# The SSD state product as three fp32r products of rounded parts and remainders

### What is the reference?

```python
cb = jnp.einsum('bclgn,bcsgn->bclsg', cc, bc)
y_diag = jnp.einsum('bclsgj,bcsgjp->bclgjp', cb[..., None] * decay, xc)
decay_states = jnp.exp(a_cs[:, :, -1:] - a_cs)
states = jnp.einsum('bclgn,bclgjp->bcgjpn', bc, xc * decay_states[..., None])
...
def step(h, inp):
    st, dec = inp
    h_new = h * dec[..., None, None] + st
    return h_new, h
...
y_off = jnp.einsum('bclgn,bcgjpn->bclgjp', cc, prev) * jnp.exp(a_cs)[..., None]
```

### What does the change do?

The state product takes four tiles in place of two, and three fp32r matmuls in place of one fp32 matmul. ScalarE writes b_nat_hi in bc_out, ahead of its copy to b_nat_cb, and xdt_decayed_hi in a new part, decayed_hi. VectorE writes both remainders, b_nat_lo and xdt_decayed_lo, in a new part, decayed_lo, whose place is one slot behind decayed_cb. TensorE waits for the two remainders. Once, ahead of the SSD steps, the negated copy of the cumulated decay is gone and a subtraction stands for the addition.

```diff
@@ -105,8 +105,8 @@
 SSD_STAGES = (
     ("PE", "x_and_bc", 1), ("PE", "products", 4), ("ACT", "load_decay", -7),
     ("ACT", "load_start_decay", 4), ("ACT", "bc_out", 1), ("ACT", "start_decay", 5),
-    ("ACT", "squares", 7), ("ACT", "clamp_0", -3), ("ACT", "clamp_1", -2), ("ACT", "decay", -1), ("DVE", "x_dt", 2),
-    ("DVE", "decayed_cb", 3), ("DVE", "new_state", 5), ("DVE", "gated_y", 5), ("POOL", "mask_cb", 0),
+    ("ACT", "squares", 7), ("ACT", "decayed_hi", 3), ("ACT", "clamp_0", -3), ("ACT", "clamp_1", -2), ("ACT", "decay", -1), ("DVE", "x_dt", 2),
+    ("DVE", "decayed_cb", 3), ("DVE", "decayed_lo", 4), ("DVE", "new_state", 5), ("DVE", "gated_y", 5), ("POOL", "mask_cb", 0),
     ("POOL", "x_skip_term", 1), ("POOL", "sum_tiles", 1))
 RIDES = {}
 
@@ -212,6 +212,10 @@
         st = sb("state", [P, SEQ], 178)
         yo = sb("y_off", [P, SEQ], 180)
         bncb = sb("b_nat_cb", [P, 2 * P], 182)
+        b_hi = sb("b_nat_hi", [P, P], 183.5, F32R)
+        b_lo = sb("b_nat_lo", [P, P], 182, F32R)
+        xcd_hi = sb("xdt_decayed_hi", [P, SEQ], 193.5, F32R)
+        xcd_lo_of = [sb(f"xdt_decayed_lo{i}", [P, SEQ], o, F32R) for i, o in enumerate((142, 174))]
         sq2 = sb("y_sq_sums", [P, NT, P], 203.5)
         sq1 = sb("y_sq_pair", [P, 2 * P], 205.5)
 
@@ -239,8 +243,7 @@
         pcol = sb("param_cols", [P, 3, P], 195.5)
         small = sb("small", [P, 512], 197)
         dt = sb("dt", [P, NT, NH], 199)
-        nacs = sb("neg_acs", [P, NT, NH], 199.5)
-        cdec = sb("chunk_decay", [P, NT, NH], 193.5)
+        cdec = sb("chunk_decay", [P, NT, NH], 199.5)
         dsk = sb("d_cols", [P, 16], 200.25)
         dtr = sb("dt_raw", [P, NT, NH], 200.5)
         nA = sb("neg_a", [P, NH], 201)
@@ -331,6 +334,7 @@
          d_mm, d_yo, d_yd, d_yx, d_y, d_sq, d_s1, d_s2, d_sum, d_stp) = [sem("ssd_" + s) for s in (
              "xs_t", "b_cb", "b_cb_copied", "cb_masked", "seg", "exp", "m", "e2", "dd", "dexp", "cdec", "ddt", "xc", "xcd",
              "x_skip", "st_scaled", "diag", "yoff", "yadd", "yskip", "y", "sq", "sq1", "sq2", "sum", "state")]
+        d_xh, d_bl, d_xl = sem("ssd_xcd_hi"), sem("ssd_b_lo"), sem("ssd_xcd_lo")
         g_bc = sem("gnorm_broadcast")
         g_sd, g_rs, g_w, g_hi, g_lo = [sem("gnorm_" + s) for s in ("root", "rstd", "weighted", "hi", "lo")]
         so_in = [sem(f"so_in{j}") for j in range(2)]
@@ -673,7 +677,14 @@
                         if n:
                             eng.wait_ge(d_m, n)
                             eng.wait_ge(d_mm, n)
+                            eng.wait_ge(d_bl, (NT - 1) * (n // NT) + min(n % NT, NT - 1))
+                        if n % NT < NT - 1:
+                            A.activation(b_hi[:, :], PS[:, 3, 0:P], ACT.Copy)
                         A.activation(bncb[:, :], PS[:, 3, 0:2 * P], ACT.Copy).then_inc(d_bcs, 1)
+                    elif what == "decayed_hi":
+                        if n % NT < NT - 1:
+                            eng.wait_ge(d_xcd, n + 1)
+                            A.activation(xcd_hi[:, :], xcd_of[n // 8][:, :], ACT.Copy).then_inc(d_xh, 1)
                     elif what == "start_decay":
                         eng.wait_ge(d_e2, 32 * (n + 1))
                         A.activation(e2[:, :, :], e2[:, :, :], ACT.Exp).then_inc(d_e2x, 1)
@@ -894,13 +905,12 @@
                     ag, xc, xcd = ag_of[n // 8][:, n % 3, :, :], xc_of[n // 8], xcd_of[n // 8]
                     if what == "cumulated_decay":
                         eng.wait_ge(acs_tp, 1)
-                        V.tensor_scalar(nacs[:, :, :].rearrange("p t h -> p (t h)"), PS[:, 3, 0:NT * NH],
-                                        -1.0, None, ALU.mult).then_inc(acs_nat, 1)
                         V.tensor_copy(acs, PS[:, 3, 0:NT * NH]).then_inc(acs_nat, 1)
                         V.tensor_copy(cdec[:, :, :].rearrange("p t h -> p (t h)"),
                                       PS[:, 3, NT * NH:2 * NT * NH]).then_inc(acs_nat, 1)
-                        eng.wait_ge(acs_nat, 3)
-                        V.tensor_tensor(ddt, cdec[:, :, :], nacs[:, :, :], ALU.add).then_inc(d_dd, 1)
+                        eng.wait_ge(acs_nat, 2)
+                        V.tensor_tensor(ddt, cdec[:, :, :], acs.rearrange("p (t h) -> p t h", t=NT),
+                                        ALU.subtract).then_inc(d_dd, 1)
                     elif what == "end_decays":
                         eng.wait_ge(d_de, 1)
                         V.tensor_tensor(ddt, ddt, dt[:, :, :], ALU.mult).then_inc(d_ddt, 1)
@@ -962,6 +972,13 @@
                         eng.wait_ge(d_cbm, n + 1)
                         eng.wait_ge(d_exp, n + 1)
                         V.tensor_tensor(ag, ag, bncb[:, P:2 * P].unsqueeze(1).broadcast_to([P, HG, P]), ALU.mult).then_inc(d_m, 1)
+                    elif what == "decayed_lo":
+                        if cc < NT - 1:
+                            eng.wait_ge(d_bcs, n + 1)
+                            V.tensor_tensor(b_lo[:, :], bncb[:, 0:P], f32(b_hi[:, :]), ALU.subtract).then_inc(d_bl, 1)
+                            eng.wait_ge(d_xh, (NT - 1) * g + cc + 1)
+                            V.tensor_tensor(xcd_lo_of[n // 8][:, :], xcd[:, :], f32(xcd_hi[:, :]),
+                                            ALU.subtract).then_inc(d_xl, 1)
                     elif what == "new_state":
                         eng.wait_ge(d_mm, n + 1)
                         sv = st[:, :].rearrange("p (h q) -> p h q", h=HG)
@@ -1214,7 +1231,7 @@
                         ins.then_inc(acs_mm, 1)
                     if what == "cumulated_decay" and n == -1:
                         eng.wait_ge(acs_ev, 1)
-                        take(3, acs_nat, 3)
+                        take(3, acs_nat, 2)
                         for t in range(NT):
                             T.transpose(PS[:, 3, t * NH:(t + 1) * NH], acsT[:, t * P:(t + 1) * P],
                                         ident[0:NH, 0:NH])
@@ -1267,12 +1284,13 @@
                         T.matmul(PS[:, 3, P:2 * P], bc[:, g, tok], bc[:, NG + g, tok], start=True,
                                  stop=True).then_inc(d_bc, 1)
                     if what == "products":
-                        ag, xc, xcd = ag_of[n // 8], xc_of[n // 8], xcd_of[n // 8]
+                        ag, xc = ag_of[n // 8], xc_of[n // 8]
                         if cc < NT - 1:
-                            eng.wait_ge(d_xcd, n + 1)
-                            eng.wait_ge(d_bcs, n + 1)
+                            eng.wait_ge(d_bl, (NT - 1) * g + cc + 1)
+                            eng.wait_ge(d_xl, (NT - 1) * g + cc + 1)
                             take(6, d_stp, (NT - 1) * g + cc + 1)
-                            T.matmul(PS[:, 6, :], bncb[:, 0:P], xcd[:, :], start=True, stop=True)
+                            three(PS[:, 6, :], (b_hi[:, :], b_lo[:, :]),
+                                  (xcd_hi[:, :], xcd_lo_of[n // 8][:, :]), True, True)
                         if cc:
                             eng.wait_ge(d_stp, (NT - 1) * g + cc)
                             take(4, d_yd, n + 1)
```

### Where does the old version spend its time?

How to read it: one execution, slowest core, us unless ns; L and a number is a source line. 1 busy time by engine, 2 the same in 40 slices (tenths; PEclk the granted TensorE clock), 3 DMA queues, 4 the chain that set the end, 5 groups by cost and what they waited for, 6 DMA issues and landing times.

```text
span 1033.9 us, 13178 instructions
## 1 busy us (share of the span) xinstructions
PE 1017.9 (98%) x4969; PEld 830.5 (80%) x4969; DVE 640.9 (62%) x886; ACT 466.0 (45%) x833; POOL 99.7 (10%) x132
## 2 busy tenths in 40 slices
PE   6999999999999999999999999999999999999997
PEld 6887777777888888878888888898888888888886
DVE  5537998785566686896664544566666676641332
ACT  6235665454555636665643222444444444331233
POOL 3001111110221220122230100000000000000000
PEclk9999999999999999999999999999999999999999
DMA  7622122223546333544362643222332223232222
GB/s 230 127 89 82 44 80 82 82 82 102 162 98 191 112 111 110 149 129 144 112 198 97 245 163 102 80 84 90 113 107 96 81 81 122 83 129 95 91 73 81
DMA packets 123640, 116.99 MB, mean 113 GB/s; under 512 B 21357, under 2 KB 111797, under 8 KB 123589
## 3 DMA queue, kind: packets, MB, share of 16 engines
q1 hardware_dynamic: 95653, 95.26, 29.8%
q10 hardware_dynamic: 25344, 12.59, 4.8%
q0 software_dynamic: 2592, 8.46, 2.3%
HBM read 109.93 MB, written 6.36 MB: 112 GB/s over the span
## 4 chain that ended last, share of the span: by engine, by line
PE 86%; DVE 10%; ACT 1%; issue 1%; DMA 1%; SPq 0%; DVEq 0%; ACTq 0%
PE banks L1188 27%; PE banks L1190 26%; PE banks L1189 26%; DVE conv_acc L1136 3%; DVE w_lo L840 2%; PE banks L1287 1%; PE banks L1280 1%; PE banks L1275 1%; PE banks L1235 1%; PE banks L1201 1%; PE banks L1255 1%; ACT probs L618 1%; DMA x_nat<-in_x 1%; PE banks L1263 1%; DVE small L919 1%
## 5 line engine op out<-in xcount | busy, mean ns | idle before, releaser
L840 DVE TENSOR_TENSOR w_lo<-w_raw,w_hi 128x1024 fp32r<-128x1024 f32 (+1 forms) x166 | 200.4, 1247 | 126.6 <-ACT w_hi L580 125.2
L580 ACT ACTIVATE w_hi<-w_raw 128x1024 fp32r<-128x1024 f32 (+1 forms) x170 | 166.7, 1029 | 112.0 <-PE banks L1190 110.5
L1188 PE MATMUL banks<-xn_hi,w_hi 128*128 128x512 f32 x528 | 212.4, 402 | 0.7 <-DVE w_lo L840 0.5
L1189 PE MATMUL banks<-xn_lo,w_hi 128*128 128x512 f32 x528 | 206.3, 391 | 0.0
L1190 PE MATMUL banks<-xn_hi,w_lo 128*128 128x512 f32 x528 | 206.1, 390 | 0.0
L1188 PE MATMUL banks<-hn_hi,w_hi 128*128 128x512 f32 (+1 forms) x376 | 141.3, 376 | 0.0
L1189 PE MATMUL banks<-hn_lo,w_hi 128*128 128x512 f32 (+1 forms) x376 | 141.2, 375 | 0.0
L1190 PE MATMUL banks<-hn_hi,w_lo 128*128 128x512 f32 (+1 forms) x376 | 141.2, 375 | 0.0
L1188 PEld LDWEIGHTS banks<-xn_hi,w_hi 128*128 128x128 f32 x528 | 99.2, 188 | 31.4 <-issue 11.1
L1190 PEld LDWEIGHTS banks<-xn_hi,w_lo 128*128 128x128 f32 x528 | 99.1, 188 | 21.7
L1189 PEld LDWEIGHTS banks<-xn_lo,w_hi 128*128 128x128 f32 x528 | 99.3, 188 | 18.8
(11 more groups left out here) (209 smaller groups left out, 1456.1 us busy)
## 6 DMA issues: line engine op xcount, KB each, us to landing
w_raw<-in_w_in SPq DMA_DIRECT2D x29, 1024.0 KB, 5.3
w_raw<-in_w_up SPq DMA_DIRECT2D x22, 1024.0 KB, 5.1
decay<-acs_scratch ACTq DMA_DIRECT2D x16, 512.0 KB, 5.8
w_raw<-in_w_ssd_o SPq DMA_DIRECT2D x8, 1024.0 KB, 5.2
w_raw<-in_w_down SPq DMA_DIRECT2D x8, 1024.0 KB, 5.1
w_raw<-in_w_in SPq DMA_DIRECT2D x16, 256.0 KB, 4.5
w_raw<-in_w_attn_o SPq DMA_DIRECT2D x16, 256.0 KB, 4.6
decay_off<-acs_scratch ACTq DMA_DIRECT2D x32, 128.0 KB, 3.5
```

Of the source, the lines that this page charges most:

```text
L580: A.activation(whi[:, c % 2, lo_:hi_], raw[:, c % 2, lo_:hi_], ACT.Copy).then_inc(w_rounded, 1)
L840: V.tensor_tensor(wlo[:, c % 2, lo_:hi_], raw[:, c % 2, lo_:hi_], f32(whi[:, c % 2, lo_:hi_]), ALU.subtract).then_inc(w_split, 1)
L1188: T.matmul(out_, w[0], m[0], start=first, stop=False)
L1189: T.matmul(out_, w[0], m[1], start=False, stop=False)
```

### What were the times without the change?

| | |
|---|---|
| median of three runs | 1036.72 us |
| profiled execution: its time, its span | 1035.6 us, 1033.9 us |
| TensorE matmul (PE) busy | 1017.9 us, 98% |
| TensorE weight loads (PEld) busy | 830.5 us, 80% |
| VectorE (DVE) busy | 640.9 us, 62% |
| ScalarE (ACT) busy | 466.0 us, 45% |
| GpSimd (POOL) busy | 99.7 us, 10% |
| granted clock of TensorE | 0.999 |
| share of PE in the chain that ended last | 86% |
| state product (L1275): records, first and last start | 24, 270.1 us and 507.6 us |

### What was predicted before the run?

TensorE, busy 98% of the span, was taken to bound the kernel where the change acts. New waits of 14.0 us less 2.0 us saved made it 12.0 us slower: 1048.5 us, range 1043 to 1052 us.

### What happened to the run time?

New time over old: 1.0202, so slower.

The kernel after the change takes 1058.2 us (median of four runs, 1054.65 to 1058.67) against 1036.51 us before in the same session; the ratio is 1.0202, with a 95% interval of 1.0190 to 1.0214. The profiled execution after took 1058.67 us, its span is 1056.9 us, and its granted clock is 0.989 where it was 0.999.

A forecast was written before the change was run, and what follows sets the result against it.

The forecast's parts named there:

- the kernel gets slower, and why: TensorE's state product waits for decayed_lo, late in VectorE's order: 12.0 us slower in all; chance of slower 0.88.
- The gain: On TensorE, three fp32r matmuls take 0.69 us against 0.86 us for the fp32 product; twelve products give back 2.0 us.
- the sum: New waits of TensorE in steps 6, 8, 9, 10 and 14, 14.0 us, less 2.0 us saved: 12.0 us slower.
- Single waits: TensorE's waits for the remainders: 1.5 us in step 6, 2.9 in 8, about 4.5 in 9, 2.8 in 10, 2.3 in 14.
- somewhat caught up: In step 10 the remainder falls behind the split ending at 455.4 us, against 451.45; VectorE's catching up makes the wait 2.8 us.
- The roundings are off the path: ScalarE's added roundings, like the one operation fewer in the set-up, were taken to cost or save no time.
- The way to the other side: VectorE catches up during TensorE's waits, idle places make good the first ones; only 2.0 us saved stay, 1034.7 us; faster 0.06.

### Why was the prediction wrong?

The main cause of the 21.7 us is that TensorE stands idle in six of the twelve state products until VectorE has written the remainders, and that in four of them its clock falls to the lower level in the wait or just behind it. Of the 24.3 us lost in these six steps, 16.7 us are the waiting, net of the faster product, and 7.5 us the clock; the other six products give back 1.1 us. The evidence: with the waits filled with throw-away matmuls the clock stayed at 1.00 and the kernel took 1051.74 us instead of 1058.2. With all roundings in place and the old waits it took 1039.28 us; with the new waits and the old fp32 product, 1061.13 us.

- **That the kernel gets slower, and why, was right.** The prediction read from the order of VectorE's instructions that the new remainders fall behind the convolution taps (step 8), behind the weight splits (steps 6, 9, 10) and behind a long product of decay (step 14), while TensorE stands ready. All five waits are in the trace of the kernel after, four of them for the reason given. In step 14 the size came near, 1.9 us for 2.3, but in part by luck: the product of decay, 2.64 us in the kernel before, took 1.23 us, and it was the remainder of B behind it that took 1.57 us, where step 9 has 0.28; what stretches these instructions is not shown. A sixth wait of 0.8 us, in step 13, was not foreseen: there the remainder of xdt_decayed waited 1.13 us for ScalarE's rounding and took 1.96 us.
- **The gain was right.** Twelve products at 0.17 us, 2.0 us in all, were forecast; the six steps without a wait gave 1.1 us, 0.18 us each.
- **The step that failed: the sum priced a wait by its length alone.** The sum counted a new wait in full, and as no more than that; it left out that a wait can lower TensorE's clock for the work behind it. Of the 9.7 us between the forecast of 1048.5 us and the 1058.2 us, 6.5 us came back in the medians when the waits were filled with matmuls (1051.74 us); the other 3.2 us lie in the terms that were mis-sized, below. After the 5.2 us wait of step 9 the next 5.7 us ran at a granted clock of 0.50, and 0.56 to 0.64 was granted behind the waits of steps 6, 8 and 10. Worked out from these four stretches, (1 - clock) times length is 4.3 x 0.36 + 4.0 x 0.42 + 5.7 x 0.50 + 4.6 x 0.44 = 8.1 us, an estimate; set step against step, the traces with and without filled waits give 7.5 us. The kernel before had run at 0.999 and gave no price for a wait between matmuls, but it did give a sign: at the end of its span, where TensorE had no matmul left, the granted clock was 0.73 (1029.0 to 1033.9 us). The Trainium skill, in "TensorE: Matmul & The Clock Gate", Part 1: The HAM clock gate, says that a gate sets the array's clock by how busy the array has been, with half rate as the idle state; the traces here agree (0.50 behind the wait of step 9, 1.00 with the wait filled).
- **Single waits were mis-sized.** Start to start, less the 0.23 us of one matmul, TensorE's pauses were 2.1, 2.7, 5.2, 5.2, 0.8 and 1.9 us in steps 6, 8, 9, 10, 13 and 14, together 17.7 us (from unrounded rows), where 14.0 us were forecast (1.5, 2.9, 4.5, 2.8, none and 2.3; for step 8 the prediction's own 428.0 and 425.2 give 2.8). The largest miss is step 10, 5.2 us where 2.8 were forecast: the prediction took VectorE to have somewhat caught up. It had in fact idled 2.97 us ahead of the convolution taps, waiting for ScalarE; but the order of its work was the same as before, the remainders stood behind a split of weights again, and that split waited another 1.08 us for ScalarE. The loss there with the wait filled, net of the product's gain and of the wait that the kernel before had there, was 4.5 us.
- **"The roundings are off the path" was nearly right.** With all roundings kept but the old waits and the old product, they push VectorE back far enough to cost 2.8 us (1039.28 against 1036.46), in two waits, for xdt_decayed (1.87 us) and for a bank to be emptied (1.14 us). In the changed kernel this share is not seen as a row of its own.
- **The way to the other side, that TensorE's waits let VectorE catch up, did not come about.** Here a wait did not shorten the next one, since the same order of work came round again: steps 9 and 10 waited 5.2 us each.

The range ended at 1052 us; the kernel with filled waits, which pays for the waiting alone, took 1051.74 us. So the range had room for the waits that were mis-sized, and none for the clock.

### What carries over to other kernels?

Before an operand is split for a cheaper matmul, look up where the new remainder stands in the fixed order of the engine that writes it: a saving of 0.17 us a product turned into waits of up to 5.2 us, because the remainder stood behind a weight split. Where TensorE has run at full clock, price a new wait of some microseconds at more than its length, as work behind it may run at half rate; here 17.7 us of waiting in six places carried 7.5 us of that. To tell the two apart, fill the wait with matmuls that are thrown away: what comes back is the clock. Whether the change pays with the remainders moved ahead of the weight split was not tried; with the change kept only in the six steps that don't wait, the kernel took 1037.89 us, no faster than before.

### What did the runs show of the hardware?

The fall of the clock does not follow from the length of a wait alone in these traces: waits recorded as 1.93 and 2.52 us were followed by a granted clock of 0.64 and 0.58 in the trace of the change, and waits of 1.92 and 2.51 us in the same steps, in the trace of the kernel with the new waits and the old fp32 product, by 1.00. A wait of 1.72 us was followed by 1.00 in the trace of the change, and waits of 5.00 us by the lower clock in both traces. Nor does the clock fall at a fixed place: after the shortest of the four waits, TensorE's first three matmuls still came 0.23 to 0.30 us apart, as at full clock, and the eight products with the state behind them took 1.58 us; after the 5.00 us waits the first matmuls already came 0.42 to 0.57 us apart. That clock losses differ from execution to execution fits the spread of the executions (1054.65 us at a clock of 0.995, the other three of the change 1058.1 to 1058.7 us at 0.989 to 0.991), but only one execution of each kernel was traced, so which waits made the difference in the others stays open.

With the lower clock granted, the eight products with the state took 1.91 us instead of 1.05 us.
